# A two-layer streaming encoder on eight cores: who waits at the end of the program, and which queue carries the last pass's stores

## The edit

A new method `finish` replaces the barrier at the end of the program: only SyncE's list gets the final waits, for every engine's counter (SyncE's and PE's among them where they exist) and every DMA lane. In the last pass (the last pair of tiles, layer 1) the stores that took GpSimd's queue go to SyncE's: the 16 stores of `glp` and the 8 stores of `yp`; the two state outputs `nbp` and `nap` stay on GpSimd. Besides, the 31-tap weights of channel group 0 lie at column 820 of `smp`, not 600, with the resources that this column overlaps in their list, and the buffer index is taken modulo 3, which gives 0 and 1 as before, since there are two entries.

```diff
+    def finish(self):
+
+        waits = [(e, self.count[e]) for e in self.ENG if self.count[e] > 0]
+        waits += [(("dma", lane), 16 * n) for lane, n in self.lane_n.items()]
+        kn = self.known["sp"]
+        self.streams["sp"].append(([(k, v) for k, v in waits if kn.get(k, 0) < v], None, None))
+
...
-                P.sq = "sp" if pr == 0 or len(passes) == 2 else "pool"
+                P.sq = "sp" if pr == 0 or len(passes) == 2 or pr == len(tiles) // 2 - 1 and l == DEPTH - 1 else "pool"
...
-            o = 600 + ew_j.index(j) * DEPTH * KB + l * KB + k
+            o = 820 + ew_j.index(j) * DEPTH * KB + l * KB + k
...
-                o = 600 + n * DEPTH * KB
-                DMA(smp[:, o:o + DEPTH * KB], cwe[j], (), ("xw",) + HR(SS) + RA(SS, "ya") + RA(SS, "yb"), "xw", eng="pool")
+                o = 820 + n * DEPTH * KB
+                DMA(smp[:, o:o + DEPTH * KB], cwe[j], (), ("xw",) + HR(SS) + RA(SS, "ya") + RA(SS, "yb") + sum((CO(SS, c) for c in range(NCH)), ()) + (R(SS, "v"),), "xw", eng="pool")
...
-            i = P.ew.index((T, j)) % 2
+            i = P.ew.index((T, j)) % 3
...
-        S.barrier()
+        S.finish()
```

## The computation

```python
def mixer_layer(x, ...):
    h = rmsnorm(x, norm_g)
    (a_b, a_c, a_x, a_z, b_in, b_z, c_u, c_v, c_z, g_a, g_b, g_c) = split(h @ w_in)
    conv_a_out, new_a = causal_dwconv(prev_a, a_c * a_x, conv_a_w)             # 3 taps
    y_a = a_b * conv_a_out * silu(a_z)
    glu = b_in[..., :W_B] * sigmoid(b_in[..., W_B:])
    conv_b_out, new_b = causal_dwconv(prev_b, glu, conv_b_w)                   # 31 taps
    y_b = silu(layernorm(conv_b_out + conv_b_b)) * silu(b_z)
    y_c = gelu(c_u) * chunk_spatial_mix(layernorm(gelu(c_v)), w_s, b_s) * silu(c_z)
    m = (sigmoid(g_a + gb[0]) * (y_a @ w_branch[0])
         + sigmoid(g_b + gb[1]) * (y_b @ w_branch[1])
         + sigmoid(g_c + gb[2]) * (y_c @ w_branch[2]))
    return x + m @ w_out, new_a, new_b, v
```

## Where the time went without the edit

| what | before |
|---|---|
| median of 3 executions | 4305.78 us (4301.25 to 4576.11) |
| the profiled execution, its own time | 4298.67 us |
| span of its slowest core (core 6) | 4297.1 us |
| spans of the eight cores | 4275.0 to 4297.1 us |
| PE busy | 4139.4 us (96%) |
| DVE busy | 2320.9 us (54%) |
| ACT busy | 1578.3 us (37%) |
| POOL busy | 211.9 us (5%) |
| queue of SyncE (q1), share of the 16 DMA engines | 29.8%, 377.40 MB |
| queue of GpSimd (q0) | 13.5%, 113.75 MB |

### Its profile

How to read it: one execution, slowest core, us unless ns; L and a number is a source line. 1 busy time by engine, 2 the same in 40 slices (tenths; PEclk the granted TensorE clock), 3 DMA queues, 4 the chain that set the end, 5 groups by cost and what they waited for, 6 DMA issues and landing times.

```text
span 4297.1 us, 72177 instructions; the slowest of 8 cores (4275.0 to 4297.1 us)
## 1 busy us (share of the span) xinstructions
PE 4139.4 (96%) x24601; PEld 1941.1 (45%) x25036; DVE 2320.9 (54%) x3637; ACT 1578.3 (37%) x2586; POOL 211.9 (5%) x560
## 2 busy tenths in 40 slices
PE   7999999989989999999999999999999999999998
PEld 3444444444434444444444444444444444444443
DVE  3574444644367543774457743576437754377534
ACT  3254232262423622336252451325333362233622
POOL 0100000100000000100001000010001000010000
PEclk9999999999999999999999999999999999999999
DMA  9885678865777312452254422453235521345212
GB/s 164 155 175 139 159 202 187 177 140 139 179 212 181 123 69 88 154 150 95 77 176 136 138 75 79 144 148 112 79 113 183 137 107 69 124 135 161 76 69 94
DMA packets 186373, 571.56 MB, mean 133 GB/s; under 512 B 34224, under 2 KB 100256, under 8 KB 142496
## 3 DMA queue, kind: packets, MB, share of 16 engines
q1 hardware_dynamic: 151280, 377.40, 29.8%
q0 software_dynamic: 23712, 113.75, 13.5%
q10 hardware_dynamic: 11024, 75.76, 4.8%
HBM read 518.72 MB, written 128.05 MB: 151 GB/s over the span
## 4 chain that ended last, share of the span: by engine, by line
PE 85%; DVE 5%; issue 4%; DMA 3%; ACT 3%; SPq 0%; DVEq 0%; ACTq 0%; POOL 0%; POOLq 0%
PE ps L619 56%; PE ps L591 15%; PE ps L851 4%; PE ps L1260 4%; PE ps L1079 4%; ACT tmp_t L252 1%; DVE tmp_t L258 1%; ACT ya L252 1%; PE ps L683 1%; DVE tmp_t L255 1%; DVE co L255 1%; PE ps L1145 1%; DMA tmp_t<-x 1%; DVE co L735 1%; DVE tT L255 0%
## 5 line engine op out<-in xcount | busy, mean ns | idle before, releaser
L619 PE MATMUL ps<-hT,wring 128*128 128x512 bf16 x8837 | 2018.3, 380 | 46.1 <-DVE tmp_t L255 18.5
L619 PEld LDWEIGHTS ps<-hT,wring 128*128 128x128 bf16 x9088 | 877.7, 98 | 1088.6 <-issue 62.3
L255 DVE TENSOR_TENSOR tmp_t<-ps,tmp_t 128x512 f32<-128x512 f32 (+1 forms) x756 | 480.0, 637 | 991.5 <-PE ps L619 844.4
L252 ACT ACTIVATE tmp_t<-ps 128x512 f32<-128x512 f32 (+3 forms) x966 | 549.1, 584 | 893.6 <-PE ps L619 509.6
L591 PE MATMUL ps<-hT,wring 128*128 128x512 bf16 x3113 | 719.6, 382 | 21.0 <-ACT tmp_t L252 11.6
L252 ACT ACTIVATE tmp_t<-ps,pc 128x512 f32<-128x512 f32 (+1 forms) x432 | 277.0, 645 | 971.7 <-PE ps L619 916.5
L591 PEld LDWEIGHTS ps<-hT,wring 128*128 128x128 bf16 x3200 | 305.4, 98 | 359.7 <-issue 25.2
L252 ACT ACTIVATE tmp_t<-co 128x512 bf16<-128x512 f32 x256 | 157.4, 627 | 477.2 <-DVE co L262 464.8
L255 DVE TENSOR_TENSOR tmp_t<-tmp_t 128x512 f32<-128x512 f32 (+2 forms) x292 | 188.5, 645 | 184.7 <-ACT tmp_t L252 168.2
L735 DVE SCALAR_TENSOR_TENSOR co<-smp,co 128x512 f32<-128x512 bf16 x360 | 269.5, 748 | 24.1 <-DVE co L735 0.5
L252 ACT ACT_TABLE_LOAD x153 | 196.3, 1283 | 133.8 <-PE ps L591 31.5
(11 more groups left out here) (110 smaller groups left out, 2492.9 us busy)
## 6 DMA issues: line engine op xcount, KB each, us to landing
wring<-wbf SPq DMA_DIRECT2D x196, 1024.0 KB, 5.8
wring<-wblk POOLq DMA_DIRECT2D x76, 1024.0 KB, 13.2
wbf<-wring ACTq DMA_DIRECT2D x68, 1024.0 KB, 6.7
wring<-glp SPq DMA_DIRECT2D x258, 135.0 KB, 4.5
wring<-cwd SPq DMA_DIRECT2D x116, 256.0 KB, 5.4
tmp_t<-xp SPq DMA_DIRECT2D x56, 512.0 KB, 6.6
tmp_t<-x SPq DMA_DIRECT2D x32, 512.0 KB, 5.5
yp<-tmp_t POOLq DMA_DIRECT2D x24, 512.0 KB, 4.1
```

The lines of the kernel that those rows point to most:

```text
L252: S.op("act", lambda e: e.activation(out=out, in_=in_, func=func, **kw), reads=reads, writes=writes)
L255: S.op(eng, lambda e: e.tensor_tensor(out=out, in0=in0, in1=in1, op=op), reads=reads, writes=writes)
L619: ins = e.matmul(outs[i], lhsT=wk(sl[i], kk, jj * 128), rhs=rr[i][:, kk, 0:NT], start=(kk == 0), stop=(kk == 7))
```

## On the chip

The kernel needs nearly the same time, 0.34% less.

| what | before | after |
|---|---|---|
| median of 9 executions each | 4316.22 us | 4298.51 us |
| the lowest of them | 4301.25 us | 4289.8 us |
| the profiled execution | 4298.67 us | 4289.8 us |
| spans of the eight cores in it | 4275.0 to 4297.1 us | 4272.9 to 4288.2 us |
| issue of the last store of `yp` to the end of the span, all eight cores | 12.1 to 12.2 us | 3.6 to 3.7 us |

Ratio after to before 0.9966, 95% interval 0.995 to 0.9983, that is 7 to 22 us less.

The account below looks back on a forecast made before the run. TensorE was taken to bound the kernel. A quicker issue and landing (1 us) and four engines without final lists (2 us), with the other terms 0, took 3 us from about 4302 us: 4299 us, range 4289 to 4308 us.

Parts of the forecast that it names:

- What bounds the kernel: Whole kernel: TensorE, busy 96% of the span, longest wait 0.2 us in the last pass; the change touches none of its work.
- The stores in SyncE's queue during the pass cost nothing: Last pass: `glp` stores enter SyncE's queue between weight loads; counted 0, as an earlier 20.0 us wait went unnoticed by TensorE.
- The rival, a late weight load passed on to TensorE: Next stage's weights: a 20.0 us SyncE wait passed on in full to TensorE, about 4320 us; no separate chance given.
- The moved weights and the modulo: The other edits, to the weights' place and the buffer index: counted as 0.
- GpSimd's walk through its list after its last store: End of program: GpSimd's final waits, about a hundred lanes, estimated at 6 of the 9.2 us.
- the 9.2 us behind the landing: End of program: what remains of 12.10 us without computation after the last `yp` store's data land, neither computation nor data.
- SyncE now walks through a similar list, so most of this stays on the path: End of program: SyncE's final waits after its own last store replace GpSimd's, so most of the estimated 6 us remains.
- Four engines that no longer walk through their lists: End of program: four engines drop their final waits; counted as 2 us saved.
- Quicker issue and landing: Last `yp` store, moved from GpSimd's queue to SyncE's: counted as 1 us saved.
- The sum: Whole kernel: 1 us and 2 us saved, 3 us less of about 4302 us, giving 4299 us.

## Looking back

### Why the prediction was right, and its gain three times too small

**What bounds the kernel: right.** TensorE was said to bound the program, with nothing of its work touched. In the last pass its longest wait is 0.4 us before and after, on the slowest cores, and the last store is issued at 4285.0 and 4284.6 us. (The prediction read 0.2 us as the longest; a row of 0.4 us stood beside it. Nothing in the sum rests on the difference.)

**The stores in SyncE's queue during the pass cost nothing: right.** SyncE waited 20.0 us for a `glp` store before and 1.5 us after, and TensorE noticed neither. The rival, a late weight load passed on to TensorE for about 4320 us, did not come. With only the stores moved and the old barrier kept, the ratio was 1.0005 (0.9984 to 1.0025). The moved weights and the modulo were not tried by themselves; the last pass with them has no longer wait of TensorE than without.

**GpSimd's walk through its list after its last store: right in kind and nearly in size.** It was estimated as 6 us of the 9.2 us behind the landing. GpSimd has 111 final waits, the trace has them from 4285.0 to 4292.0 us, and doubling them made the end 7.0 us longer, so they are 7.0 us, at 0.063 us each. They begin with the store's issue and not behind the landing, which takes 2.9 us and ends long before they do. The Trainium skill ("Advanced Engine Details and Errata", section Network/Comms) gives 50-100 ns for reading a semaphore's value from a sequencer; the 63 ns here and the 53 ns on SyncE lie in that range, the 0.11 us from one wait to the next on TensorE just above it, and whether a satisfied wait is such a read no run shows.

**What follows the list: a term that the prediction did not have.** Of the 9.2 us it left some 3 us without a name. The trace names them. When GpSimd is through its waits at 4292.0 us it runs a DRAIN of 4.88 us, on all eight cores, and 0.2 us later the program ends: 7.0 + 4.9 + 0.2 = 12.1 us.

**"SyncE now walks through a similar list, so most of this stays on the path": this step failed.** It turned a saving of over 8 us into one of 3 us. The list is about half as long, since SyncE has already waited for many of the lanes in its own work: 59 entries, not 111. At 0.053 us that is 3.1 us, and it runs while the last store's data are still under way, which takes 2.6 us. SyncE's own DRAIN takes 0.007 us. So the whole tail is now 3.6 us: 0.4 us from the store's issue to the first wait, 3.0 us of waits with the landing beside them, and 0.2 us. I had the price of a wait and never counted the lists of the two engines, which the code would have told me.

**The main cause of the measured outcome** is that GpSimd no longer walks through 111 final waits after the last store, and that its DRAIN of 4.9 us, which came behind them, now runs long before the end. The time from the last store's issue to the end fell from 12.1 to 3.65 us on every core. Of these 8.5 us, 6.4 us come with the new end alone: with SyncE waiting and the stores still on GpSimd's queue the tail was 5.7 us, because GpSimd's DRAIN then began with the store's issue and not 7.0 us later. The other 2.0 us come with the stores' move to SyncE's queue, after which GpSimd's last store, and with it its DRAIN, lies some 340 us before the end.

**Four engines that no longer walk through their lists: counted as 2 us.** As long as GpSimd had its list they cost nothing: left to GpSimd alone the list kept the tail at 12.1 us. But they were only 0.5 us from being the last: taken from GpSimd alone, the lists left a tail of 6.7 us, with TensorE through its 65 waits at 6.5 us, and 5.7 us once these lists were gone too. So they had to go for the whole gain, though not for the reason that was given.

**Quicker issue and landing: counted as 1 us.** From the end of VectorE's last operation to the issue it is 0.16 us in place of 0.6 us: 0.4 us. The quicker landing (2.6 in place of 2.9 us) gave nothing against the kernel before, where the data had landed over 4 us before GpSimd was through its list. What the stores' move gave in the tail is GpSimd's DRAIN: under the old barrier, with all five lists in place, it took 2.9 us in place of 4.9 us, and the tail 10.0 in place of 12.1 us. Why the DRAIN is shorter when GpSimd's last store lies far back, and what it waits for, no run shows.

**The sum.** 8.5 us in the tail are a ratio of 0.998, inside the measured 0.995 to 0.9983, whose middle is 14.6 us. No run shows a place for the other 6 us. The programs that are the same up to the last store issue it on their slowest core at 4285.0 us (the kernel before), 4279.7 us (GpSimd alone waits) and 4276.8 us (GpSimd's list twice), and the lowest time of the kernel before was 4301.25 us beside the change and 4289.23 us beside the experiments, so such a difference comes and goes without a change. With the new end alone the ratio was 0.9987 (0.9976 to 0.9999), and its 6.4 us are 0.9985. The range of 4289 to 4308 us held the time, though its centre rested on 3 us, not on 8.5. That the median of 4298.51 us is so near to the 4299 us is luck: the median before lay 14 us above the 4302 us from which the 3 us were taken.

### What to carry to other kernels

A wait that is already satisfied still costs its engine time, here 0.05 to 0.11 us by the engine, so a final barrier over a hundred lanes on the engine that issues the last store puts several microseconds behind the last data. Let one engine wait for everything at the end, the one that knows most lanes already, and give it the last stores as well. Leave GpSimd nothing to do near the end: its DRAIN of 3 to 5 us started only when its list was done. Before costing such a change, count the entries in each engine's list and read from the trace when each engine's last wait and its DRAIN end; and read effects of a few microseconds in a place that is the same on all cores, not in the total.

### What I had not expected of the hardware

- Five engines that walk through lists of waits at once do not slow each other: 12.1 us with all five lists and 12.1 us with GpSimd's alone.
- A wait costs a little more on GpSimd (0.063 us) than on SyncE (0.053 us), and most on TensorE (0.11 us, 58 waits from 4285.0 to 4291.4 us in the kernel before).
- GpSimd's DRAIN at the end of the program took 4.9 us whether its last store was 7.0 or 14.1 us old, 5.4 us when it began with that store's issue, and 2.9 us when the last stores had gone through SyncE's queue. SyncE's took 0.007 us behind its own last store. The store had landed 2.9 us behind its issue, so the 4.9 us that begin after 7.0 or 14.1 us are no wait for its data; what they are stays open.
